# A recurrence in blocks: fewer wide products woven between its small ones, and a queue of their own for the convolution's taps

## The edit

TensorE's `batch` takes the number of half grains that follow a product: none behind `L`, `AK` and `RB`, one behind every other product as before. The other four engines' walks are shortened to match, from five half grains to two. VectorE holds the taps of the convolution in `V.taps` and the rest in `V.aside`; behind each split it does one step of the taps, or, when there is none, one of the aside. The convolution's next block and the first `cq` tile now empty the taps' queue alone; the aside is emptied at the end of the recurrence.

```diff
--- before.py
+++ after.py
@@ -526,7 +526,8 @@
                     V.wait_ge(HIGH.after("split", x))
                     hi, lo = split_hi[x % SPLITS], split_lo[x % SPLITS]
                     V.tt(lo[:, :, :], source, hi[:, :, :].bitcast(F32), SUB).then_inc(*LOW.step("split", x))
-                    next(V.aside, None)
+                    if next(V.taps, "none") == "none":
+                        next(V.aside, None)
                 elif what == "done":
                     vector_take(V, x)
 
@@ -629,7 +630,7 @@
                 V.tt(mix[:, m, :], b, wtmp, MUL).then_inc(*VR.step("wide", *name))
             elif kind == "conv" and name[3] == 1:
                 m = mix[:, name[2], :]
-                drain(V)
+                drain(V.taps)
                 V.wait_ge(PR.after("wide", *name))
                 V.wait_ge(VR.last())
                 V.tt(m, m, b, MUL).then_inc(*VR.step("wide", *name))
@@ -640,9 +641,9 @@
                 V.wait_ge(SR.after("wide", "conv", l, j, 2))
                 V.wait_ge(VR.last())
                 V.tt(cu[:, 2:S + 2], cch, b, MUL).then_inc(*VR.step("wide", *name))
-                V.aside = chain(V.aside, conv_taps(V, l, j))
+                V.taps = conv_taps(V, l, j)
             elif kind == "cq" and name[2] == 0:
-                drain(V)
+                drain(V.taps)
             elif kind == "out":
                 l, m = name[1:]
                 z = mix[:, m, :]
@@ -704,9 +705,9 @@
                 V.wait_ge(XBACK[m % 4].after(m))
                 V.tt(x_ring[m % 4], x_ring[m % 4], b, ADD).then_inc(*VR.step("wide", *name))
 
-        def drain(V):
-
-            for _ in V.aside:
+        def drain(work):
+
+            for _ in work:
                 pass
 
         def conv_taps(V, l, j):
@@ -979,7 +980,7 @@
                 for half in range(2):
                     u = l, j, half
                     meet_before(Q, *u)
-                    weave(Q, 5)
+                    weave(Q, 2)
                     m3 = [P, HC, P]
                     Q.wait_ge(VR.after("LT", *u))
                     Q.tt(XT, LT, bc(level1T, m3, 1), MUL).then_inc(*GR.step())
@@ -1055,7 +1056,7 @@
                 next(tail, None)
                 weave(Y, 4)
                 for half in range(2):
-                    weave(Y, 5 + 14 + 5)
+                    weave(Y, 2 + 14 + 5)
                     for c in range(HC * half, HC * half + HC):
                         if c < NC - 1:
                             weave(Y)
@@ -1115,7 +1116,7 @@
             u = l, j, half
             cs = range(half * HC, half * HC + HC)
 
-            def batch(reader, name, pairs, *after, width=P):
+            def batch(reader, name, pairs, *after, width=P, beside=1):
 
                 b, freed = side.take(reader, *name)
                 T.wait_ge(freed)
@@ -1126,7 +1127,7 @@
                     lhsT, rhs = pairs(i, c)
                     m = T.mm(v3[:, i, :], lhsT, rhs, True, True)
                 m.then_inc(*PR.step(*name))
-                weave(T)
+                weave(T, beside)
 
             if half == 0:
                 b, freed = side.take(VR, "bonus", l, j)
@@ -1143,10 +1144,10 @@
                     t = T.tr(b.rearrange("p (a b) -> p a b", b=P)[:, i, :], m[:, i, :], ident)
                 t.then_inc(*PR.step(name, *u))
             batch(VR, ("LT", *u), lambda i, c: (bbd[:, i, :], abd[:, i, :]))
-            batch(VR, ("L", *u), lambda i, c: (abd[:, i, :], bbd[:, i, :]))
-            batch(VR, ("AK", *u), lambda i, c: (kbd[:, i, :], abd[:, i, :]))
+            batch(VR, ("L", *u), lambda i, c: (abd[:, i, :], bbd[:, i, :]), beside=0)
+            batch(VR, ("AK", *u), lambda i, c: (kbd[:, i, :], abd[:, i, :]), beside=0)
             rch = rr.rearrange("p (a b) -> p a b", b=C)
-            batch(VR, ("RB", *u), lambda i, c: (bbd[:, i, :], rch[:, c, :]), GR.after("r", l, j), width=C)
+            batch(VR, ("RB", *u), lambda i, c: (bbd[:, i, :], rch[:, c, :]), GR.after("r", l, j), width=C, beside=0)
             batch(VR, ("RK", *u), lambda i, c: (kbd[:, i, :], rch[:, c, :]), width=C)
             for m in LEVELS:
                 batch(SR, ("Z", *u, m), lambda i, c: (LM[:, i, :], XT[:, i, :]),
@@ -1264,7 +1265,8 @@
                 next(tail, None)
             for j in range(CONV // P):
                 until(V, "conv", l, j, 3)
-            drain(V)
+            drain(V.taps)
+            drain(V.aside)
             VR.note("all", "rwkv", l)
             meet(V, "rwkv", l)
 
@@ -1303,11 +1305,8 @@
             V.wait_ge(GR.after("masks", l))
             weave(V)
             V.tt(LT, bank("LT"), bc(strictT, m3, 1), MUL).then_inc(*VR.step("LT", *u))
-            weave(V)
             V.tt(Lm, bank("L"), bc(strict, m3, 1), MUL).then_inc(*VR.step("L", *u))
-            weave(V)
             V.tt(AK, bank("AK"), bc(strictT, m3, 1), MUL).then_inc(*VR.step("AK", *u))
-            weave(V)
             V.tt(RB, bank("RB", C), bc(inclT, [P, HC, C], 1), MUL).then_inc(*VR.step("RB", *u))
             weave(V)
             V.tt(RK, bank("RK", C), bc(inclT, [P, HC, C], 1), MUL).then_inc(*VR.step("RK", *u))
@@ -1456,7 +1455,7 @@
 
             for name, o in (("atok", atok), ("ktok", ktok), ("vtok", vtok)):
                 E.act(o, bank(name), ACT.Copy).then_inc(*SR.step(name, *u))
-            weave(E, 5)
+            weave(E, 2)
             for m in LEVELS:
                 weave(E)
                 E.act(ZT, bank("Z", m), ACT.Copy).then_inc(*SR.step("Z", *u, m))
@@ -2671,7 +2670,7 @@
             tail_tensor(T)
 
         def vector(V):
-            V.walk, V.weave, V.aside = Walk(items), vector_weave, iter(())
+            V.walk, V.weave, V.aside, V.taps = Walk(items), vector_weave, iter(()), iter(())
             begin_vector(V)
             for l in range(L1):
                 rwkv_vector(V, l)
```

## What the kernel has to compute

```python
# first block, twice: u = x @ w_in, split; three branches; x = layer_norm(ALPHA x + mix @ w_out)
def _short_conv_branch(b_gate, c_gate, h, gate, conv_w):
    u = c_gate * h
    S = u.shape[1]
    up = jnp.pad(u, ((0, 0), (CONV_K - 1, 0), (0, 0)))
    y = sum(conv_w[j] * up[:, j:j + S] for j in range(CONV_K))
    return b_gate * y * jax.nn.silu(gate)

def _rwkv7_scan(r, decay, k, v, a_vec, b_vec):
    ...
    def step(state, inp):
        r_t, w_t, k_t, v_t, a_t, b_t = inp
        sa = jnp.einsum('bhvk,bhk->bhv', state, a_t)
        state = (state * w_t[:, :, None, :] + sa[..., None] * b_t[:, :, None, :]
                 + v_t[..., None] * k_t[:, :, None, :])
        return state, jnp.einsum('bhvk,bhk->bhv', state, r_t)
    ...

def _rwkv7_branch(...):
    ...
    y = _rwkv7_scan(r, decay, k, v, -kk, kk * a)
    yf = y.astype(jnp.float32)
    ym = jnp.mean(yf, -1, keepdims=True)
    yv = jnp.mean(jnp.square(yf - ym), -1, keepdims=True)
    y = ((yf - ym) * lax.rsqrt(yv + RWKV_GN_EPS)).astype(v.dtype)
    y = y * gn_g.reshape(RWKV_HEADS, RWKV_N) + gn_b.reshape(RWKV_HEADS, RWKV_N)
    y = y + jnp.sum(r * k * r_k, axis=-1, keepdims=True) * v
    return y.reshape(B, S, RWKV_DIM) * jax.nn.silu(gate)
```

## The kernel as it stood

| | before |
|---|---|
| time, median of 3 runs | 3990.69 us (3989.88 to 3992.89) |
| the profiled execution's own time, its span | 3990.85 us, 3988.8 us |
| mean granted TensorE clock | 0.983 |
| PE busy, share of the span | 3783.9 us, 95% |
| DVE / ACT / POOL busy | 1936.7 / 1370.9 / 342.5 us |
| wide matmul, mean of one | 419, 393 and 392 ns (three kinds) |
| small matmul 128x128 of the levels, mean of one | 275 ns |
| VectorE's split of a grain, mean of one | 710 ns |
| GpSimd's mask of a level (`mix<-Lm,level`), mean of one | 1380 ns |
| GpSimd's first two products of a unit, mean of one | 1283 and 1630 ns |
| chain that ended last | PE 84%, DVE 10%, ACT 3%, DMA 1%, issue 1% |

### One profiled run, no edit

The page is one execution under the profiler, slowest core; times in us unless marked ns, Lnnn a source line. Parts: engine busy times, 40 slices in busy tenths (PEclk is TensorE's granted clock), DMA queues, the critical chain, the costliest instruction groups (busy, mean ns, idle before and its releaser), DMA issues.

```text
span 3988.8 us, 45009 instructions
## 1 busy us (share of the span) xinstructions
PE 3783.9 (95%) x18388; PEld 2995.7 (75%) x18388; DVE 1936.7 (49%) x3369; ACT 1370.9 (34%) x2510; POOL 342.5 (9%) x355
## 2 busy tenths in 40 slices
PE   8999998799998999998799998999999999999999
PEld 6878787466786878787656686777877777777887
DVE  5353544333555454535423567556944444444432
ACT  4232332233424332323233433333233444443322
POOL 2111102000121111111000131000000000000000
PEclk9999999899999999999999999999999999999999
DMA  3111111111122111111111122532333333234433
GB/s 144 53 64 53 53 54 55 40 53 53 66 93 77 64 53 63 54 53 53 43 53 53 53 95 94 153 120 106 122 106 95 131 114 110 82 120 145 142 132 116
DMA packets 88301, 337.48 MB, mean 85 GB/s; under 512 B 25504, under 2 KB 25888, under 8 KB 55200
## 3 DMA queue, kind: packets, MB, share of 16 engines
q1 hardware_dynamic: 88096, 334.61, 24.8%
HBM read 303.12 MB, written 31.46 MB: 84 GB/s over the span
## 4 chain that ended last, share of the span: by engine, by line
PE 84%; DVE 10%; ACT 3%; DMA 1%; issue 1%; SPq 0%; DVEq 0%; ACTq 0%
PE bank L151 83%; DVE weights_lo L159 2%; DVE mix L159 1%; PE bank L154 1%; ACT weights_hi L192 1%; DVE t L176 1%; DVE c_powers L159 1%; DVE mix L176 1%; ACT mix L192 0%; DVE abd L167 0%; DMA ld_bc<-in_bc 0%; ACT carried L192 0%; DVE diff L159 0%; ACT t L192 0%; DVE rs L176 0%
## 5 line engine op out<-in xcount | busy, mean ns | idle before, releaser
L151 PE MATMUL bank<-xhi,weights_hi 128*128 128x512 f32 x3072 | 1288.1, 419 | 63.1 <-DVE weights_lo L159 23.4
L159 DVE TENSOR_TENSOR weights_lo<-weights,weights_hi 128x512 fp32r<-128x512 f32 x976 | 689.4, 710 | 1076.8 <-ACT weights_hi L192 1072.5
L151 PE MATMUL bank<-xhi,weights_lo 128*128 128x512 f32 x3072 | 1207.9, 393 | 0.0
L151 PE MATMUL bank<-xlo,weights_hi 128*128 128x512 f32 x3072 | 1204.5, 392 | 0.0
L192 ACT ACTIVATE weights_hi<-weights 128x512 fp32r<-128x512 f32 x976 | 608.7, 627 | 1133.8 <-PE bank L151 1130.5
L151 PEld LDWEIGHTS bank<-xhi,weights_hi 128*128 128x128 f32 x3072 | 583.9, 190 | 200.7 <-issue 65.3
L151 PEld LDWEIGHTS bank<-xhi,weights_lo 128*128 128x128 f32 x3072 | 579.7, 189 | 128.4
L151 PEld LDWEIGHTS bank<-xlo,weights_hi 128*128 128x128 f32 x3072 | 583.4, 190 | 102.8 <-issue 8.5
L151 PEld LDWEIGHTS bank<-mix 128*128 128x128 f32 x1792 | 232.0, 191 | 35.6 <-ACT mix L192 18.1
L151 PE MATMUL bank<-mix 128*128 128x128 f32 x1792 | 237.0, 275 | 13.5 <-ACT mix L192 13.5
L151 PE MATMUL bank<-mix_hi,weights_hi 128*128 128x512 f32 x512 | 206.7, 404 | 8.3 <-DVE mix_lo L159 6.9
(11 more groups left out here) (386 smaller groups left out, 4213.4 us busy)
## 6 DMA issues: line engine op xcount, KB each, us to landing
weights<-in_wide SPq DMA_DIRECT2D x244, 1024.0 KB, 4.9
small_w<-in_narrow SPq DMA_DIRECT2D x10, 1024.0 KB, 4.9
spill<-cos SPq DMA_DIRECT2D x36, 256.0 KB, 2.0
spill<-sin SPq DMA_DIRECT2D x36, 256.0 KB, 2.0
head<-spill SPq DMA_DIRECT2D x32, 256.0 KB, 4.2
gate<-spill SPq DMA_DIRECT2D x32, 256.0 KB, 2.7
x_scratch<-mix SPq DMA_DIRECT2D x16, 256.0 KB, 5.8
ld_bc<-in_bc SPq DMA_DIRECT2D x16, 256.0 KB, 3.1
```

The costliest lines, as they stand in the source:

```text
L151: return Nothing() if self.e is None else self.e.matmul(o, lhsT, rhs, start=start, stop=stop)
L159: return Nothing() if self.e is None else self.e.tensor_tensor(o, a, b, op)
```

## Measured

Change in run time: -0.73%.

| | before | after |
|---|---|---|
| time, median of 4 runs each | 3991.45 us (3989.88 to 3992.89) | 3962.73 us (3957.28 to 3966.84) |
| ratio, 95% interval | | 0.9927 (0.991 to 0.9944) |
| the profiled execution's own time, its span | 3990.85, 3988.8 us | 3963.47, 3961.4 us |
| mean granted TensorE clock | 0.983 | 0.985 |

What follows compares the result with a forecast made beforehand. TensorE was taken to bound the kernel; two layers of 10 + 2.5 + 6.5 make 38 us, less 5 for uncovered masking and 2 for other shifts: 31 us, so 3960 us, range 3945 to 3978.

Steps and rivals of the forecast that it cites:

- supply of wide products in the last block: Fourth block's last unit and tail: half-steps saved earlier fill them, about 10 of 14.2 us idle back, 2 to 3 of clock.
- second term: Fourth block's prelude: a separate taps queue spares the forced normalisation, giving 5.5 us and about 1 us of clock.
- with the taps in their own queue only they are forced: Fourth block's prelude: cq's first tile empties only the taps, normalisation goes one step a split; 5.5 us.
- The cost: Behind L, AK and RB nothing covers the masking: 0.3 us a unit, 5 us in 16 units.
- The tail: Behind the fourth block's last unit: 8 half-steps left for it, the last normalisation staying partly bare.

## Afterwards

### Why the prediction was right, and where its terms were not

**The main cause is the supply of wide products in the last block.** Each of the first three blocks spends six half grains (groups of six wide matmuls) fewer behind the products `L`, `AK` and `RB`, where TensorE was waiting for nothing, and the last block, which used to run out of them, spends 18 more. It grew by 13.9 and 12.0 us in the two layers for 24.8 us of work (18 x 1.38): 10.9 and 12.8 us of it went into time in which TensorE had idled or run at half clock. Its idle time there fell from 15.6 to 7.8 us a layer. The prediction had 12.5 us a layer for this: 10 of idle time and 2.5 of clock. Two runs bear it out. With the thinned weave alone, VectorE's queue as before, the kernel took 3958.1 us, a ratio of 0.9914 to the kernel before against the change's 0.9927, their intervals overlapping. With the change kept but the last 24 half grains a layer shut out of the recurrence, the last unit idled as before (busy 45.8 of 60 us against 60.0) and the kernel took 3972.0 us, 9 us more in span. That is less than the 11 and 12 us that came back in the last block of each layer, since the same half grains, done behind the recurrence, filled 7 us a layer of idle or slow time there.

**The second term had the right size and the wrong owner.** The prediction gave 6.5 us a layer for the fourth block's prelude (what stands ahead of its first unit) and ascribed it to VectorE's own queue for the convolution's taps, which keeps a forced drain from running the previous block's normalisation too. The stretch into that block fell by 13.8 and 14.6 us, 8.3 of which is work moved away: 5.5 and 6.4 us of gain. But the queue isn't needed for it. What forces the normalisation (four reciprocals and four products of VectorE) there is that the first tile of `cq`, one of the last wide products of the list, comes due inside the prelude; with 18 half grains unspent it comes due later, inside the unit, and the reciprocals go one by one between the splits. With the thinned weave alone they did so, and the stretch was 160.8 us, as with the whole change (160.7). With the queue alone and the weave as before the kernel gained 8.6 us in all (3983.3 us against 3991.9): a second road to most of the same saving, and nothing on top of the first. That the forecast had the right size here is luck in part. The step that failed is "with the taps in their own queue only they are forced", which is true, but was taken as the cause of the gain without asking whether the other half of the change moves the item that does the forcing.

**The cost was placed wrong.** The prediction took 5 us for products laid bare behind the masks, 0.3 us a unit. No such waits came: in none of the 16 units does TensorE wait between `LT` and the first level. It priced the stretch behind `LT`, two half grains and four small products, at 9 us by adding durations, 2.4 us for a half grain; by starts it takes 6.4 us, and even that was enough for GpSimd's work, put at 6 us. The loss came in the second block's prelude instead: the stretch into it is 4.7 and 5.2 us shorter where 8.3 us of work had left it, 3.6 and 3.1 us lost, with 5.2 us idle and clock 0.94 in the first layer against 3.5 us and 1.00. Two of TensorE's waits grew there, in the kernel after (timeline, idle before in brackets):

```profile
251.52 0.50 PE L151 MATMUL bank<-xhi,weights_hi 128*128 128x512 f32 x1 [1.78 <-DVE weights_lo L159]
...
266.43 1.90 PE L151 MATMUL bank<-abd,bbd 128*128 128x128 f32 x8 [2.22 <-DVE mix L159]
```

The first, on VectorE's split, had been 0.75 us, the second, on the bonus product that VectorE reads out just ahead of `LT`, 1.55 us. It shows too with the weave thinned alone (162.4 and 163.3 us), so the queue isn't its cause; why VectorE comes later there was not isolated.

**The tail stayed barer than forecast.** The prediction had about 10 of 14.2 idle us back, with the last normalisation partly bare. Of the idle time up to `rs` 7.9 us a layer came back. The eight half grains left for the tail, the stretch behind the last unit, cover the first waits of the last normalisation, but not its reciprocals and products: 6.0 of 7.7 us are left.

**Sum.** Last blocks 23.7 us, fourth preludes 11.9 us, less 6.7 us in the second blocks' preludes; the stretches into the third blocks lose 0.2 us in the first layer and gain 0.8 us in the second; the first layer's start and the stretch between the layers lose 1.2 and 0.2 us, and what follows the second recurrence 0.7 us. That is the 27.4 us by which the span fell; the median fell by 28.7 us. The forecast was 38 less 7, 31 us: its gains were put at 25 and 13 us, its losses at 7, and they measured 23.7, 11.9 and some 8 net.

**Where the half grains are taken from matters, by about 11 us.** With three behind the inverse's levels left out instead of the three behind the masks the kernel took 3973.8 us, 11 us more than the change: blocks 0 and 1 were as short, but further waits of 1.2 to 2.1 us stood among the levels of blocks 2 and 3.

### What to carry to other kernels

Filler work is a stock: list how many pieces each stage may take and how many it spends, and look where the stock is empty; a piece spent where its engine would not have waited is one missing there. When filler moves, everything tied to its order moves too, here a forced drain of another engine's queue, so before crediting a second edit ask whether the first already moves what it mends. And price a piece of pipelined work by the distance between starts, not by the sum of durations: best of all by what one stretch loses when the piece leaves it (here 1.38 us, where durations said 2.4).

### What the runs showed of the hardware

A wide matmul's row has 0.39 to 0.48 us, but at full clock the next starts 0.23 us later, six in 1.48 us. The Trainium skill, page "TensorE: Matmul & The Clock Gate", section "Back-to-back issue gap", gives N/2.4 + 2.5 ns for an isolated matmul at full clock, that is 216 ns for 512 columns, and says that this over-counts in a stream of weight loads and matmuls, where it gives 131 ns. Here the stream takes 230 ns, slightly more than the former figure and far from the latter, and the measurement decides.

The granted clock went to half around the longest waits, but not only there. In the tail its mean was 0.55 from 740 to 750 us before, around the end of a bare wait of 7.7 us, and 0.66 from 730 to 740 us after, around the end of one of 6.0 us (0.50, that is 1.2 of 2.4 GHz, from 731 to 737.5 us). In the second block's prelude, after, it was 0.50 from 253.0 to 256.4 us, behind a wait of 1.8 us, and the longest single wait of that prelude was 2.2 us.
